# Attention without a stage of inputs: loads by chunks, and transposes of V, kept keys and cache keys spread over the head pairs

**Trace summary.** How to read it: one execution, slowest core, us unless ns; L and a number is a source line. 1 busy time by engine, 2 the same in 40 slices (tenths; PEclk the granted TensorE clock), 3 DMA queues, 4 the chain that set the end, 5 groups by cost and what they waited for, 6 DMA issues and landing times. The chain is left out here.

```text
span 3967.7 us, 77440 instructions
## 1 busy us (share of the span) xinstructions
PE 3692.9 (93%) x32984; PEld 3111.6 (78%) x32984; DVE 1811.6 (46%) x3145; ACT 1159.6 (29%) x1959; POOL 414.8 (10%) x316
## 2 busy tenths in 40 slices
PE   6789989999999999959969995999999999999997
PEld 2389978888888888746669995777778888888886
DVE  2733334444444445458853333434454444455443
ACT  1411112222222222226631222323332333333322
POOL 1310112122212121100000000001100110000001
PEclk9999999999999999969979997999999999999999
DMA  6712221211111211250043332233334334333332
GB/s 199 233 66 68 70 68 53 65 55 61 57 60 57 63 56 55 49 195 17 17 157 117 111 104 85 81 106 85 91 103 125 93 96 138 95 96 96 112 98 67
DMA packets 491795, 359.19 MB, mean 91 GB/s; under 512 B 25024, under 2 KB 477272, under 8 KB 490464
## 3 DMA queue, kind: packets, MB, share of 16 engines
q1 hardware_dynamic: 443456, 295.24, 25.0%
q10 hardware_dynamic: 48032, 59.46, 4.5%
HBM read 273.30 MB, written 81.34 MB: 89 GB/s over the span
## 5 line engine op out<-in xcount | busy, mean ns | idle before, releaser
L544 PE MATMUL proj_ps<-h_hi,w_hi 128*128 128x416 f32 x1680 | 603.9, 359 | 14.9 <-POOL w_lo L529 14.8
L544 PE MATMUL proj_ps<-h_lo,w_hi 128*128 128x416 f32 x1680 | 602.6, 359 | 0.0
L544 PE MATMUL proj_ps<-h_hi,w_lo 128*128 128x416 f32 x1680 | 602.2, 358 | 0.0
L1744 PE MATMUL ff_ps<-h_hi,ff_hi 128*128 128x512 f32 x1024 | 407.2, 398 | 21.0 <-DVE ff_lo L2248 21.0
L1744 PE MATMUL ff_ps<-hidden_hi,ff_hi 128*128 128x512 f32 x1024 | 403.7, 394 | 1.8 <-DVE ff_lo L2248 1.8
L1744 PE MATMUL ff_ps<-h_lo,ff_hi 128*128 128x512 f32 x1024 | 400.6, 391 | 0.0
L1744 PE MATMUL ff_ps<-h_hi,ff_lo 128*128 128x512 f32 x1024 | 400.5, 391 | 0.0
L1744 PE MATMUL ff_ps<-hidden_lo,ff_hi 128*128 128x512 f32 x1024 | 399.3, 390 | 0.0
L1744 PE MATMUL ff_ps<-hidden_hi,ff_lo 128*128 128x512 f32 x1024 | 398.8, 389 | 0.0
L2135 ACT ACTIVATE ff_hi<-ff_raw 128x1024 fp32r<-128x1024 f32 x256 | 270.5, 1057 | 395.3 <-PE ff_ps L1744 389.2
L2248 DVE TENSOR_TENSOR ff_lo<-ff_raw,ff_hi 128x1024 fp32r<-128x1024 f32 x256 | 316.4, 1236 | 122.9 <-ACT ff_hi L2135 122.7
(11 more groups left out here) (306 smaller groups left out, 5582.1 us busy)
## 6 DMA issues: line engine op xcount, KB each, us to landing
ff_raw<-in_w_ff SPq DMA_DIRECT2D x256, 512.0 KB, 4.1
keep_proj<-proj_out ACTq DMA_DIRECT2D x140, 208.0 KB, 1.9
ada_w<-in_w_ada SPq DMA_DIRECT2D x24, 1024.0 KB, 5.8
w_raw<-in_w_in SPq DMA_DIRECT2D x42, 512.0 KB, 3.9
gates<-keep_proj SPq DMA_DIRECT2D x80, 208.0 KB, 2.5
keep_proj<-proj_out SPq DMA_DIRECT2D x70, 208.0 KB, 1.9
rows_mixed<-keep_proj SPq DMA_DIRECT2D x16, 896.0 KB, 5.8
x_then_x<-keep_xT SPq DMA_DIRECT2D x40, 208.0 KB, 2.5
```

Of the source, the lines that this page charges most:

```text
L544: mm = pe.matmul(self.ps[u][:, 0:BW], w[:, par, kk, :], a[:, kk, cols], start=(kk == 0 and j == 0), stop=(kk == KD - 1 and j == 2))
L1744: mm = pe.matmul(out, w(i), x(kt), start=(first and i == 0 and j == 0), stop=(last and i == n - 1 and j == 2))
```

**Starting point.**

| | before |
|---|---|
| median of 3 runs | 3962.51 us (3958.93 to 3973.31) |
| the profiled execution: its own time, and its span | 3969.37 us, 3967.7 us |
| mean granted TensorE clock | 0.966 |
| PE (TensorE matmul) busy | 3692.9 us, 93% |
| DVE (VectorE) busy | 1811.6 us, 46% |
| ACT (ScalarE) busy | 1159.6 us, 29% |
| ACT's first exponential of attention | 1747.50 us |

**Reference program.**

```python
def chunk_band_attention_prompt(q, k, v, table):   # each 64-frame chunk: its own and the 8 chunks before
    ...
    k_off = jnp.arange(BAND) - WINDOW
    bias = rel_bias(table, jnp.arange(CHUNK), k_off)
    def one_chunk(ci):
        ...
        return band_attend(qc, kc, vc, bias, (start + k_off) >= 0)

def band_attend(q, k, v, bias, valid):
    s = jnp.einsum("bqhd,bkhd->bhqk", q, k).astype(jnp.float32) * ATT_SCALE + bias
    s = jnp.where(valid, s, jnp.finfo(jnp.float32).min)
    p = jax.nn.softmax(s, axis=-1).astype(v.dtype)
    return jnp.einsum("bhqk,bkhd->bqhd", p, v)
```

**Patch.** The block of inputs goes. The distances are written to DRAM in the block of constants at the start of the kernel. In the core's block q and k arrive in four chunks of 512 columns (the last of 544), with the tiles of v between and behind them. Two V tiles are turned ahead of the first scores; the rest of V, the kept keys and the cache keys are 44 "extras" of two transposes each, one for each pair g, put into the two unused quarters of the third PSUM bank of turned probabilities; ScalarE copies each out. VectorE makes the bias of two heads ahead of each pair of the first query tile. The stores of the attention output move from SyncE's queue to GpSimd's. The removed function is printed above; new buffers and semaphores are left out here.

```diff
--- before.py
+++ after.py
...
+        tab = ctx.enter_context(nc.sbuf_tensor("table", [NH, 2 * REL + 1], F32))
+        ext = ctx.enter_context(nc.sbuf_tensor("distances", [NH, EXT], F32))
+        tab_loaded = ctx.enter_context(nc.semaphore("table_loaded"))
+        distances = ctx.enter_context(nc.semaphore("distances_made"))
+        written = ctx.enter_context(nc.semaphore("distances_written"))
...
+            @block.scalar
+            def _(act):
+                act.dma_start(tab[:, :], k.rel_table).then_inc(tab_loaded, 16)
+                act.wait_ge(distances, 2)
+                act.dma_start(k.ext, ext[:, :]).then_inc(written, 16)
+                act.wait_ge(written, 16)
...
                 dve.wait_ge(kept, 2)
                 r = VROW["k_a"]
                 dve.tensor_scalar(k.one_minus_ka[:, :], k.vec[:, r:r + 4], -1.0, 1.0, ALU.mult, ALU.add).then_inc(kept, 1)
+                dve.wait_ge(tab_loaded, 16)
+                near = REL + P - 1
+                dve.tensor_copy(ext[:, 0:near], tab[:, 1:near + 1]).then_inc(distances, 1)
+                dve.tensor_copy(ext[:, near:EXT], tab[:, 2 * REL:2 * REL + 1].broadcast_to([NH, EXT - near])).then_inc(distances, 1)
...
-        build_attention_inputs(nc, k, a)
+        build_attention_inputs(ctx, nc, a)
...
-def build_attention_inputs(nc, k, a):
...
+KEEP0 = (SEQ - WIN) // P
+NV = 4
+QK_CHUNKS = [slice(0, 512), slice(512, 1024), slice(1024, 1536), slice(1536, NT)]
+def size(j):
+    return P if j < NQ else DEC
+class Extra:
...
+FIRST_EXTRAS = [Extra("v", j, h) for j in range(2) for h in range(2)]
+EXTRAS = [Extra("v", j, h) for j in range(2, NQ + 1) for h in range(2)] + [
+    Extra("k", j, h) for j in range(KEEP0, NQ + 1) for h in range(2)] + [Extra("cache", c, h) for c in range(PAST // P) for h in range(2)]
...
+def build_attention_inputs(ctx, nc, a):
...
+        rows = k.proj.rearrange("(r p) t -> p r t", p=P)
...
+        spare = [w.ps_t[:, 2, 2 + i, :] for i in range(2)]
+        both_spare = w.ps_t[:, 2, 2:4, :]
+        def extra(g):
+            return EXTRAS[g] if g < len(EXTRAS) else None
...
+                def turn_extra(x, n):
+                    if x.kind == "v":
+                        pe.wait_ge(a.v_loaded[x.j % NV], 16 * (x.j // NV + 1))
+                    elif x.kind == "k":
+                        pe.wait_ge(a.qk_loaded[3], 32)
+                    else:
+                        pe.wait_ge(a.ck_loaded, 16)
+                    if n:
+                        pe.wait_ge(a.x_taken, n)
+                    for i in range(2):
+                        at = 2 * x.half + i
+                        if x.kind == "v":
+                            source = a.vT[:, x.j % NV, at, 0:x.n]
+                        elif x.kind == "k":
+                            source = a.kT[:, at, x.j * P:x.j * P + x.n]
+                        else:
+                            source = a.ck[:, x.j, at * P:(at + 1) * P]
+                        mm = pe.transpose(spare[i][0:x.n, :], source, k.ident[:, :])
+                    mm.then_inc(a.x_turned, 1)
                 def scores(g):
                     tl, p = pairs[g]
+                    if p == 0 and tl.t % 4 == 0 and tl.t < NQ:
+                        pe.wait_ge(a.qk_loaded[tl.t // 4], 32)
+                    if p == 0 and tl.t == NQ:
+                        pe.wait_ge(a.x_taken, len(FIRST_EXTRAS + EXTRAS))
...
                 def turn(g):
                     tl, p = pairs[g]
+                    x = extra(g)
                     for j, bank in enumerate(tl.banks):
+                        if j == 2 and x:
+                            pe.wait_ge(w.rest_taken, rest_through(g - 1))
+                            turn_extra(x, len(FIRST_EXTRAS) + g)
                         for i, (s, (c, n, _v, _i)) in enumerate(bank):
...
                             mm = pe.transpose(w.ps_t[0:n, j, i, 0:tl.nq], w.e[0:tl.nq, g % 2, s, c:c + n], k.ident[0:tl.nq, 0:tl.nq])
                         mm.then_inc(w.turned, 1)
+                    if x and len(tl.banks) < 3:
+                        turn_extra(x, len(FIRST_EXTRAS) + g)
...
                 def values(g):
                     tl, p = pairs[g]
+                    pe.wait_ge(a.x_taken, extras_through("v", tl.t))
+                    if tl.t == NQ:
+                        pe.wait_ge(a.cv_loaded, 16)
                     pe.wait_ge(w.first_taken, g + 1)
...
                     mm.then_inc(w.summed, 1)
+                for n, x in enumerate(FIRST_EXTRAS):
+                    turn_extra(x, n)
                 scores(0)
...
+                def make_bias(h):
+                    dve.wait_ge(a.back[h % 4], 16 * (h // 4 + 1))
+                    dve.tensor_scalar(a.bias[:, h, :], a.rev[:, h % 4, ::-1], 1.0 / SCALE, None, ALU.mult).then_inc(a.bias_turned, 1)
+                    dve.wait_ge(a.bias_turned, h + 1)
+                    dve.memset(a.bias[0:64, h, BAND - 64:BAND], NEG).then_inc(a.bias_masked, 1)
+                    dve.memset(a.bias[64:128, h, 0:64], NEG).then_inc(a.bias_masked, 1)
                 for g, (tl, p) in enumerate(pairs):
+                    if tl.t == 0:
+                        make_bias(2 * p)
+                        make_bias(2 * p + 1)
+                    if g == 3 * NP:
+                        dve.wait_ge(a.sback, 16)
+                        dve.tensor_scalar(a.sbias[:, :, :], a.srev[:, :, ::-1], 1.0 / SCALE, None, ALU.mult).then_inc(a.sbias_made, 1)
                     for s in range(2):
                         if g:
                             dve.wait_ge(w.exped, 2 * (g - 1) + s + 1)
+                        if tl.t == 0:
+                            dve.wait_ge(a.bias_masked, 4 * p + 2 * s + 2)
+                        if g == NP * NQ:
+                            dve.wait_ge(a.sbias_made, 1)
...
             @block.scalar
             def _(act):
+                def load_bias(h):
+                    act.dma_start(a.rev[:, h % 4, :], bass.AP(tensor=k.ext.tensor, offset=h * EXT, ap=[[1, P], [1, BAND]])).then_inc(a.back[h % 4], 16)
+                def take_extra(x, n):
+                    act.wait_ge(a.x_turned, n + 1)
+                    cols = slice(x.half * 2 * P, (x.half + 1) * 2 * P)
+                    if x.kind == "v":
+                        act.activation(a.V[0:x.n, x.j, cols].rearrange("p (a t) -> p a t", t=P), both_spare[0:x.n], ACT.Copy).then_inc(a.x_taken, 1)
+                    elif x.kind == "cache":
+                        act.activation(a.ckT[:, 2 * x.half:2 * x.half + 2, x.j * P:(x.j + 1) * P], both_spare, ACT.Copy).then_inc(a.x_taken, 1)
+                    else:
+                        m = x.j - KEEP0
+                        if x.half == 0 and m >= 2:
+                            act.wait_ge(a.k_stored[m % 2], 16 * (m // 2))
+                        act.activation(a.krow[0:x.n, m % 2, cols].rearrange("p (a t) -> p a t", t=P), both_spare[0:x.n], ACT.Copy).then_inc(a.x_taken, 1)
+                        if x.half == 1:
+                            act.wait_ge(a.x_taken, n + 1)
+                            dst = k.p_k[m * P:(m + 1) * P] if x.j < NQ else k.s_k
+                            act.dma_start(dst.rearrange("p h d -> p (h d)"), a.krow[0:x.n, m % 2, :]).then_inc(a.k_stored[m % 2], 16)
                 def take_rest(g):
...
                         act.activation(w.eT[:, 4 * j:4 * j + n, 0:tl.nq], w.ps_t[:, j, 0:n, 0:tl.nq], ACT.Copy).then_inc(w.rest_taken, 1)
+                    if extra(g):
+                        take_extra(extra(g), len(FIRST_EXTRAS) + g)
...
                 def take_y(tl):
...
+                for h in range(4):
+                    load_bias(h)
+                act.dma_start(a.srev[:, :, :], bass.AP(tensor=k.ext.tensor, offset=96, ap=[[1, DEC], [EXT, NH], [1, SKEYS]])).then_inc(a.sback, 16)
+                for n, x in enumerate(FIRST_EXTRAS):
+                    take_extra(x, n)
                 for g, (tl, p) in enumerate(pairs):
                     for s in range(2):
...
+                    if g < 2:
+                        for h in (4 + 2 * g, 5 + 2 * g):
+                            act.wait_ge(a.bias_turned, h - 3)
+                            load_bias(h)
                 take_rest(G - 1)
                 take_y(tiles[NQ])
+                act.wait_ge(a.k_stored[0], 16 * 3)
+                act.wait_ge(a.k_stored[1], 16 * 2)
...
             @block.sync
             def _(sp):
+                def load_v(j):
+                    if j >= NV:
+                        sp.wait_ge(a.x_turned, extras_through("v", j - NV))
+                    sp.dma_start(a.vT[:, j % NV, :, 0:size(j)], rows[:, VT:VT + NP, j * P:j * P + size(j)]).then_inc(a.v_loaded[j % NV], 16)
+                def load_qk(c):
+                    cols = QK_CHUNKS[c]
+                    sp.dma_start(a.kT[:, :, cols], rows[:, KT_:KT_ + NP, cols]).then_inc(a.qk_loaded[c], 16)
+                    sp.dma_start(a.qT[:, :, cols], rows[:, QT:QT + NP, cols]).then_inc(a.qk_loaded[c], 16)
```

(78 more changed lines are left out.)

**Effect.**

| | before | after |
|---|---|---|
| median | 3962.69 us (3958.93 to 3973.31, 6 runs) | 3943.82 us (3940.28 to 3950.47, 6 runs) |
| the profiled execution: its own time, and its span | 3969.37 us, 3967.7 us | 3946.54 us, 3944.8 us |
| mean granted TensorE clock | 0.966 | 0.970 |

What follows compares the result with a forecast made beforehand. The prediction took the kernel to wait for DMA where the change acts, with ScalarE's copies on the later pairs' path; -39 + 11 + 2 + 2 + 3 = -21 us gave about 3941 us, range 3924 to 3963 us.

Steps and rivals of the forecast that it cites:

- The head start: At the start of attention: first scores wait for about 4 MB instead of 17 MB, so come some 45 us earlier.
- The gain by pair 8: First exponential of pair 8, the first with 384 keys, at about 1728 us instead of 1766.28 us: 39 us gained.
- The forecast wait: At pair 8, for V tile 6, queued behind about 14.3 MB (43 us at 330 GB/s), swallowing most further head start.
- The price of the extras: From pair 8 on: ScalarE's extra copy before the second exponential costs about 0.3 us, 11 us for 36 extras.
- The small terms: Costs outside the copies: key stores 2 us, sample's bias and stores on another queue 2 us, distances in the constants 3 us.
- Key stores: In the pairs: issuing the five key stores on ScalarE adds about 2 us.
- Constants: In the constants at the kernel's start: writing the distances moves there, where nothing hides it, and adds 3 us.
- The sample's bias and the stores on another queue: In attention: the sample's bias and moving stores to another queue together add 2 us.
- The other side: In the pairs: TensorE stalls at many extras for V tiles, 0.8 us lost per pair, 30 us gained by pair 8; about 3970 us.

**Why the prediction was right, and the step of it that was not.**

The prediction was 3941 us, in a range of 3924 to 3963 us; measured were 3943.82 us, 18.9 us less than before. Its sum was -39 us by pair 8, +11 for ScalarE's copies of the spread transposes (the extras), +2 for the key stores, +2 for the sample's bias and the moved stores and +3 in the constants, together -21 us; measured were -38.1, +10.1, +3, +3.5 and +2.4 us. The main cause is that the first head pairs run while most of q and k is still arriving: with all of q and k awaited before the first pair, and nothing else of the change undone but the place of two V tiles in the queue, the kernel took 3970.45 us beside 3967.44 us of the kernel before, ratio 1.0006. The rest of the change, the spread transposes and the dropped stage, gains 24.4 us ahead of the first exponential (from 64.48 to 40.05 us behind the first V load in that run) and gives 24.6 us back in the pairs and the sample's tile and 2.4 us in the constants.

**The head start.** The prediction said that the first scores wait for some 4 MB instead of 17 and come some 45 us earlier. From the first V load the first exponential came after 19.32 instead of 64.48 us: 45.2 us, and DMA had moved some 4.7 MB (16.15 us at 288 GB/s) when TensorE turned the second V tile. Right.

**The gain by pair 8.** The prediction took 39 us and said that pair 8, the first with 384 keys, waits for V tile 6, which is queued behind all of q and k, and that this swallows the rest of the head start. From the first V load it was 38.1 us (83.26 to 45.21), so the size was right; the reason was the step that failed. The waits of the kernel after, 1684 to 1735 us, have these lines:

```profile
PE probs_ps L1587 <- DMA vT<-keep_proj: 18.6, 2, 9.6
DVE bias L1663 <- DMA bias_backwards<-keep_ext: 9.8, 4, 7.2
```

TensorE waited for V only twice, 18.6 us in all, and both times ahead of the first scores; at pair 8 nothing waited for a transfer. The transfers themselves were as forecast: the load of tile 6, issued at 1718.30 us, took 11.7 us, so it landed 43.2 us behind the first V load, where 43 us were forecast. But pair 8's first exponential, at 1732.03 us, does not need that tile; TensorE turned it at 1734.70 us, 4.7 us after it had come.

The 7.1 us went between pairs 0 and 7. VectorE makes the bias of heads 2 to 7 there (0.88 us a head) and waits 2.3 us for the loads of heads 4 to 7, which start only when a buffer is free. Its timeline has heads 2 to 5:

```profile
1707.46 0.49 DVE L1663 TENSOR_SCALAR bias<-bias_backwards 128x640 f32<-128x640 f32 x1
...
1708.34 0.49 DVE L1663 TENSOR_SCALAR bias<-bias_backwards 128x640 f32<-128x640 f32 x1
...
1712.84 0.49 DVE L1663 TENSOR_SCALAR bias<-bias_backwards 128x640 f32<-128x640 f32 x1 [1.61 <-DMA bias_backwards<-keep_ext]
...
1714.43 0.49 DVE L1663 TENSOR_SCALAR bias<-bias_backwards 128x640 f32<-128x640 f32 x1 [0.72 <-DMA bias_backwards<-keep_ext]
```

With the bias of all heads made ahead, these pairs took 19.94 us against 25.57 us in the run of the changed kernel beside it, and a kernel that had all of q and k in place kept the delay (26.73 us): it was the bias, not the transfers of q and k. The size was thus right by luck: two errors of like size met, a wait that was not there and work on the path that the sum had left out. The forecast wait was near all the same: in the kernel with the bias made ahead, tile 6 landed 13.6 us after its issue at 1721.14 us, and TensorE turned it at 1734.84 us, 0.1 us later.

**The price of the extras.** The prediction put ScalarE's copy on the path of a pair at 0.3 us, 11 us for 36 extras. Measured: 0.28 us a pair (4.33 against 4.055 us), 10.1 us for 36 extras. That it is the copy and its place is shown by moving it, with the issue of the key stores, behind the second exponential: a pair with an extra went back to 4.06 us, pairs 8 to 63 from 232.76 to 219.89 us and the kernel to 0.9913 of before. TensorE's two transposes cost nothing there: made twice, they left those pairs at 232.70 us. TensorE showed 94% busy from 1800 to 1820 us (18.89 of 20 us) and yet had room. The Trainium skill, "Perfetto Trace Analysis", section "Identifying the Most-Contended Engine", says that the busy share of matmuls is no good measure of how close TensorE is to its roofline; the trace agrees, since the kernel with the moved copy did a pair in 4.06 us with the same transposes. The prediction had the right engine because it followed who waits for whom in a pair, not the shares.

**The small terms.** Key stores: 2 us taken, about 3 measured, as a pair with a store takes 4.92 instead of 4.33 us and there are five. ScalarE issues the store right after its copy, ahead of the second exponential:

```profile
1830.33 0.39 ACT L1715 ACTIVATE k_rows<-probs_ps 128x256 f32<-128x256 f32 x1
1830.75 0.34 ACTq L1719 DMA_DIRECT2D out<-k_rows  x1
1831.20 0.83 ACT L1747 ACTIVATE probs<-scores,minus_max 128x640 f32<-128x640 f32 x1 [0.48 <-ACT k_rows L1715]
```

Constants: 3 us taken, 2.4 measured. The sample's bias and the stores on another queue: 2 us taken, about 3.5 measured, 1.3 ahead of the first pair of 512 keys, where VectorE makes that bias, and 2.2 at the end, where the last store goes through GpSimd's queue: from the last copy of the output to the first load of the merge 4.63 us (1977.31 to 1981.94), before 2.47 us (1996.51 to 1998.98). No run put these two back alone, so their causes are argued from the timeline and not shown.

**The other side.** TensorE stalling at many extras for V tiles, with 3970 us, did not come: past the first scores it waited for no tile.

**What to carry to other kernels.**

When a stage that waits for DMA is folded into the stage behind it, find two things before summing: what the first unit of work really needs, by bytes and by place in the queue, and where in the dependency chain of one unit each moved instruction will stand. A copy of 0.4 us on an engine that is idle a third of the time cost 0.28 us in every pair that had one because it stood ahead of the instruction that the next engine was waiting for; behind that instruction the pair took 4.06 us, as without it, which with the five key stores moved along was worth 13 us of the pairs. Work that the old stage hid under its DMA wait (here the bias) comes onto the path unless the new order hides it too.

**What the runs showed of the hardware.**

- From 1700 to 1720 us DMA moved 367 GB/s in the kernel after, 366 GB/s with all loads first and 359 GB/s in the kernel before. Other bounds show more: the kernel before moved 411 GB/s from 1694 to 1714 us, the kernel after 380 GB/s from 1706 to 1726 us. So the change did not raise the rate; it put work beside the transfers.
- 1.3 MB more on ScalarE's queue delayed the V tiles that TensorE waited for on SyncE's queue: it waited 22.2 instead of 18.6 us, and the first exponential came 22.90 instead of 19.32 to 19.67 us behind the first load. The Trainium skill, "DMA: Bandwidth & Descriptors", section "Issuing engines are not separate DMA queues", says that transfers of all issuing engines run on the same 16 engines and interleave; the runs agree.
- ScalarE's copy of 128x256 from PSUM is recorded with 0.38 to 0.39 us, but the next instruction began 0.26 us after it did (1804.37 to 1804.63): records of successive instructions overlap here, and 0.28 us is what the copy cost a pair.
- With the copies behind the second exponential TensorE shows 19.95 of 20 us busy at 4.06 us a pair; the kernel before shows 18.90 at the same period, and the kernel after 18.89 at 4.33 us. A share of 94% busy was not the limit here.
